# A gated recurrence inside a network stage: running totals in two sets, a head's steps one slot sooner, TensorE's small products in the middle of a slot

## The chip, the core and the metric

One Trainium2 chip, one NeuronCore in use. The kernel is one launch that computes a whole network block: eight feed-forward layers and four token mixers on 256 tokens of width 1024, in float32. The metric is the device time of that launch in microseconds, the median of several runs; lower is better. Engines: TensorE (PE) multiplies matrices into PSUM, VectorE (DVE), ScalarE (ACT) and GpSimd (POOL) work on elements, and SyncE's queue (SP) issues the loads of weights. Each engine runs its own list of instructions in order, and semaphores tie the lists together.

## The reference

The change touches one mixer, the gated linear recurrence (`hgrn`), which follows the first feed-forward layer. It has 8 heads of 128 key and 128 value channels. Cut to what matters:

```python
q, f, i, g = split(h @ w_in)
log_f = logaddexp(log(lb), log1p(-lb) + log_sigmoid(f))
k = -expm1(log_f);  q = silu(q);  v = i
# per head, over chunks of the 256 tokens, with a state carried on:
cum    = cumsum(log_f)                              # running totals over time
scores = einsum('td,tsd,sd->ts', q, exp(cum[t] - cum[s]) if s <= t, k)
out    = scores @ v + (q * exp(cum)) @ state
# after all heads
o = rms(out, out_gain) * silu(g)
x = x + o @ w_out
```

## The kernel before

Weights come in float32 and are split in two parts, a high one (`whi`, a ScalarE copy, line 1273) and a low one (`wlo`, a VectorE subtraction, line 1683), so that three fast products make one exact product. A *slot* is one weight tile of 1024 x 256: two halves, each loaded by SP into `raw`, split by ScalarE and then by VectorE two slots ahead of its use, and then 48 matmuls on TensorE. `first_half_done` and `slot_done` tell the other engines that a half or the whole of a slot's weights is free.

The recurrence has 16 slots and then 4 *out slots* (the product with `w_out`). Heads go in pairs, called units, u = 0 to 3. Slots 3u, 3u+1 and 3u+2 make q, f and v of unit u (j = 0, 1, 2); slots 12 to 15 make the output gates (j = 3). All engines run the same count of ticks t = 0 to 19; the order of the work in each tick is written out by hand for each engine. `HG_START` gives each head a tick, and its steps follow at fixed offsets from it:

- j = 1: VectorE evacuates f into `hg_raw` and clamps it; ScalarE makes the gates in a row of Exp and Ln (lines 1350 to 1458, and two Ln with `hg_lf`, line 1413, at the head of the next tick).
- VectorE makes the running totals with a scan (`hg_c`, line 1878) and a second table (`hg_ck`, line 1883), in the tick after the unit's last slot.
- offset 0: POOL makes 13 differences of these tables in `hg_E` (lines 2218, 2219), a set of 8 levels.
- offset 1: ScalarE exponentiates them (`decays`, lines 1365 to 1369).
- offset 2: VectorE multiplies them with the queries (`queries`, line 1809).
- offset 3: TensorE makes the scores (52 small products, lines 930 to 941) into three banks, and VectorE moves them under a mask into `hg_P` (lines 1833 to 1837).
- offset 4: TensorE multiplies probabilities and values (lines 913 to 915); ScalarE squares and copies the result.
- offset 5: TensorE sums the squares (line 902); ScalarE makes the norm (lines 1376, 1378), VectorE applies it (line 1844).

After a unit's second head POOL applies the output gate, ScalarE and VectorE split the result in two parts (lines 1381, 1816), and the out slots use it. TensorE does the steps of offsets 3 to 5 in `late(t)`, after the products of slot t, in the order norm, probabilities, scores. In slots 8, 9 and 10 it also makes a bias table for a later layer (line 971), one bank that ScalarE copies away (line 1466) in the next tick.

`split_high` for slot t+2 waits for TensorE's halves of slot t, and `split_low` for `split_high`; both stand at fixed places in the tick.

Of the kernel before, what the change touches and what calls it, by code (L numbers as in the profile page):

```python
# [25 lines left out]
P = 128  # L26
T = 256
# [105 lines left out]
def build_program(nc, io, upto=None):  # L133
# [96 lines left out]
    aux_in = sb("aux_in", [P, P], F32, spare)  # L230
    spare.close()
# [190 lines left out]
    hg_E = sb("hg_E", [P, 2, LEVELS, T], F32, region)  # L422
# [27 lines left out]
    HG_BIAS_BANK = 6  # L450
    HG_BIAS = 8
    HG_NORM = 2 * A_HEADS

    HG_START = (3, 4, 6, 7, 9, 10, 12, 13)
# [16 lines left out]
    def hg_gate(u):  # L471

        return hg_exp[2 * (u % 2)]
# [279 lines left out]
    def _(pe):  # L753
# [133 lines left out]
        def hgrn():  # L887
# [3 lines left out]
            def early(t):  # L891
                if t == 3:
                    pe.wait_ge(aux_ready, 1)

            def late(t):
# [20 lines left out]
                for hd in hg_heads(t, 3):  # L916
# [6 lines left out]
                    for half in range(2):  # L923
                        for level in range(LEVELS - 2):
                            for n in range(2):
                                at0 = P * level + P // 2 * half + HALF_BLOCK // 2 * n
                                block = P * half + HALF_BLOCK * n
                                E = hg_E[:, hd % 2, level, block:block + HALF_BLOCK]
# [9 lines left out]
                        E = hg_E[:, hd % 2, LEVELS - 2, P * half:P * (half + 1)]  # L938
                        nc.tensor.matmul(hg_all[0:HALF_BLOCK, at0:at0 + HALF_BLOCK], E[:, 0:HALF_BLOCK], E[:, HALF_BLOCK:P],
                                         start=True, stop=True, tile_position=(0, 0))  # L940
                    nc.tensor.matmul(hg_all[:, HG_CROSS:HG_CROSS + P], hg_E[:, hd % 2, LEVELS - 1, 0:P], hg_E[:, hd % 2, LEVELS - 1, P:T],
                                     start=True, stop=True).then_inc(hg_S, 1)

            for t in range(HG_TICKS):
                n = st["base"] + t
                if t < HG_QFI and t % 3 == 2:
                    value_products(n, n // 2, n % 2, "k8", xg_hi, xg_lo, st["fill"] + t, t % 2)
                elif t < HG_SLOTS:
                    products(n, n // 2, n % 2, "k8", xg_hi, xg_lo, st["fill"] + t, t % 2,
                             wait_x=(xg_ready, g_before[e]) if t == 0 else None, mid=lambda: early(t))  # L950
                else:
                    if t == HG_SLOTS:
                        pe.wait_ge(hg_oln, sum(start + 5 < HG_SLOTS for start in HG_START))
                        pe.wait_ge(bias_copied, GROUPS)
                    out_slot("hgrn_out", t - HG_SLOTS, hg_oT, 0, lambda: late(t))
                    continue
# [7 lines left out]
                late(t)  # L964
                if 0 <= t - HG_BIAS < GROUPS:
                    g = t - HG_BIAS
# [290 lines left out]
    def _(act):  # L1257
# [86 lines left out]
        def hgrn():  # L1344
# [52 lines left out]
            for t in range(HG_TICKS):  # L1397
# [8 lines left out]
                if t < HG_SLOTS:  # L1406
                    u, j = hg_slot(t)
                    n = st["base"] + t
                    if j == 2:
                        act.wait_ge(hg_s, 3 * u + 2)  # L1410
                        for a in range(2):
                            hd, cols = 2 * u + a, slice(T * a, T * (a + 1))
                            lf = nc.scalar.activation(hg_exp[1][:, cols], hg_exp[1][:, cols], ACT.Ln, scale=oml[:, hd:hd + 1], bias=lb[:, hd:hd + 1])
                        lf.then_inc(hg_lf, 1)
                    if t == 0:
                        split_high(*ahead_of(st, 0, 0), (0,))
                        stage_norm("hgrn")
                    split_high(n + 2, (n + 2) // 2, n % 2, kinds[n + 2], (0, 1) if t else (1,))
# [10 lines left out]
                    if j == 0:  # L1429
                        sigmoid_exp(3 * u + 1, hg_exp[0][:, :], hg_exp[0][:, :], -1.0)  # L1430
                    if j == 1:
                        if u:
                            act.wait_ge(hg_cum, u)
                            act.wait_ge(hg_ckd, 2 * u)
                        sigmoid_exp(3 * u + 2, hg_exp[1][:, :], hg_raw[1][:, :], -1.0)
                        sigmoid_exp(3 * u + 3, hg_exp[2][:, :], hg_raw[1][:, :], 1.0)
# [4 lines left out]
                    late(t)  # L1441
                    if j == 0:
                        sigmoid_end(3 * u + 1, hg_exp[0][:, :])
                    if j == 1:
                        sigmoid_end(3 * u + 2, hg_exp[1][:, :])
                        if u == 0:
                            act.wait_ge(lb_ready, 7)
                            nc.scalar.activation(ln_oml[:, :], lbt[:, 3, :], ACT.Ln).then_inc(hg_ln, 1)
                            act.wait_ge(hg_ln, 1)
                        if u > 1:  # L1450
                            act.wait_ge(hg_S, 2 * u - 2)
                        act.wait_ge(hg_e, 3 * u + 3)
                        nc.scalar.activation(hg_exp[2][:, :], hg_exp[2][:, :], ACT.Ln, bias=ones[:, 0:1]).then_inc(hg_l, 1)
                        act.wait_ge(hg_l, 3 * u + 3)
                        for a in range(2):
                            cols = slice(T * a, T * (a + 1))
# [856 lines left out]
```

## Time and profile before

| what | value |
| --- | --- |
| time, median of 3 runs | 2198.93 us (2197.81 to 2199.12) |
| profiled execution, time | 2199.38 us |
| profiled execution, span of the trace | 2197.6 us |
| PE, DVE, ACT, POOL busy | 97%, 73%, 59%, 26% of the span |
| the recurrence with its out slots | first product at 200.1, last ended and next layer's first at 376.8 us |

The span is what the trace covers from its first to its last instruction; the time also has what lies around it, 1.78 us in this execution. A row of a timeline gives the start, the duration, the engine, the line of the kernel, the operation, and what it writes and reads; rows of one line that stand together are merged, with their count behind an x. In brackets stand the idle time of that engine just before and the work that ended it. A duration includes the pipeline's fill and drain, so instructions that follow each other overlap a little in the rows: what a step takes on its engine is read from the start of one row to the start of the next.

### The profile page before, as it was taken

The numbers are of one execution on the slowest core, as the hardware profiler recorded it, in microseconds if no ns is written. First come the engines' busy times: TensorE is split into PE (matmuls) and PEld (weight loads), VectorE is DVE, ScalarE is ACT, GpSimd is POOL, SyncE is SP. The second block draws the span as 40 slices with busy tenths as digits, with TensorE's granted clock in tenths as the row PEclk, the third lists the DMA queues.
The fourth block names the chain that finished last, engine by engine and source line by source line (L and its number), as shares of the span: only waits on it lengthen the run. The fifth ranks groups of instructions, "written<-read, shape, count | busy, mean of one in ns | idle before, by whom it ended". The sixth has DMA issues, their size and how long they took to land.

```text
span 2197.6 us, 39614 instructions
## 1 busy us (share of the span) xinstructions
PE 2142.5 (97%) x14203; PEld 1931.8 (88%) x14203; DVE 1596.7 (73%) x1899; ACT 1301.5 (59%) x1801; POOL 572.6 (26%) x450
## 2 busy tenths in 40 slices
PE   8999888999999999999999999999999999999998
PEld 7889878888888899999888888899888888888887
DVE  7876777886787676666887688554887688677874
ACT  5664755665665466655665466454665466456663
POOL 3421542341342000000342144000342144122430
PEclk9999999999999999999999999999999999999999
DMA  6665446666567554544567466544566566634663
GB/s 207 192 202 168 147 156 217 198 199 195 164 194 227 156 171 151 158 148 156 158 194 223 149 193 211 167 149 135 172 191 206 165 191 195 189 114 144 191 217 99
DMA packets 371157, 387.92 MB, mean 177 GB/s; under 512 B 11334, under 2 KB 366031, under 8 KB 371056
## 3 DMA queue, kind: packets, MB, share of 16 engines
q1 hardware_dynamic: 357104, 369.14, 53.9%
q10 hardware_dynamic: 13952, 17.41, 2.5%
q8 instruction: 66, 1.08, 0.2%
q14 instruction: 35, 0.29, 0.0%
HBM read 376.02 MB, written 10.49 MB: 176 GB/s over the span
## 4 chain that ended last, share of the span: by engine, by line
PE 87%; DVE 7%; ACT 4%; issue 1%; POOL 0%; DMA 0%; ACTq 0%; DVEq 0%
PE ps L816 43%; PE ps L817 23%; PE ps L770 3%; PE ps L771 3%; PE ps L772 3%; DVE wlo L1683 1%; PE ps L791 1%; DVE xg L1701 1%; PE ps L792 1%; PE ps L793 1%; PE ps L860 1%; PE ps L862 1%; PE ps L861 1%; ACT whi L1273 1%; PE ps L1001 1%
## 5 line engine op out<-in xcount | busy, mean ns | idle before, releaser
L1683 DVE TENSOR_TENSOR wlo<-raw,whi 128x1024 fp32r<-128x1024 f32 (+2 forms) x652 | 880.3, 1361 | 159.3 <-ACT whi L1273 158.2
L816 PE MATMUL ps<-xg,whi 128*128 128x512 f32 x2816 | 981.6, 392 | 5.3 <-DVE wlo L1683 2.0
L1273 ACT ACTIVATE whi<-raw 128x1024 fp32r<-128x1024 f32 (+2 forms) x652 | 720.8, 1113 | 201.1 <-PE ps L817 131.5
L817 PE MATMUL ps<-xg,wlo 128*128 128x256 f32 x2816 | 794.6, 282 | 0.0
L816 PEld LDWEIGHTS ps<-xg,whi 128*128 128x128 f32 x2816 | 529.3, 188 | 118.9 <-DVE xg L1701 3.3
L817 PEld LDWEIGHTS ps<-xg,wlo 128*128 128x128 f32 x2816 | 533.1, 189 | 0.2
L816 PE MATMUL ps<-hT,whi 128*128 128x512 f32 x1408 | 488.5, 390 | 0.0
L817 PE MATMUL ps<-hT,wlo 128*128 128x256 f32 x1408 | 397.1, 282 | 0.0
L816 PEld LDWEIGHTS ps<-hT,whi 128*128 128x128 f32 x1408 | 264.3, 188 | 55.4
L817 PEld LDWEIGHTS ps<-hT,wlo 128*128 128x128 f32 x1408 | 266.2, 189 | 0.0
L2177 POOL TENSOR_TENSOR gate_r<-gate,r 128x512 f32<-128x512 f32 x88 | 189.6, 2154 | 288.7 <-DVE gate L1761 288.7
L770 PE MATMUL ps<-xg,whi 128*128 128x256 f32 x576 | 165.5, 287 | 1.9 <-ACT hg_v L1426 1.3
L771 PE MATMUL ps<-xg,whi 128*128 128x256 f32 x576 | 161.4, 280 | 0.0
L772 PE MATMUL ps<-xg,wlo 128*128 128x256 f32 x576 | 161.1, 280 | 0.0
L2182 POOL TENSOR_TENSOR hT<-h,hT 128x512 f32 x88 | 117.2, 1331 | 159.8 <-ACT hT L1326 159.8
L2180 POOL TENSOR_TENSOR gate_s<-gate_r,gate_s 128x512 f32<-128x512 f32 x88 | 114.9, 1306 | 154.8 <-ACT gate_s L1320 154.8
L1315 ACT ACTIVATE gate_e<-gate 128x512 f32<-128x512 f32 x88 | 55.7, 633 | 137.2 <-DVE gate L1761 137.2
L1779 DVE SCALAR_TENSOR_TENSOR x<-ps,x 128x512 f32<-128x512 f32 x32 | 22.1, 691 | 157.6 <-PE ps L817 157.6
L1765 DVE TENSOR_SCALAR gate_e<-gate_e 128x512 f32<-128x512 f32 x88 | 129.6, 1472 | 5.6 <-ACT gate_e L1315 5.6
L2169 POOL TENSOR_TENSOR acc<-acc,sq 128x512 f32<-128x512 f32 x13 | 18.2, 1402 | 376.8 <-ACT sq L1285 376.8
L770 PEld LDWEIGHTS ps<-xg,whi 128*128 128x128 f32 x576 | 108.9, 189 | 5.7 <-issue 2.8
L771 PEld LDWEIGHTS ps<-xg,whi 128*128 128x128 f32 x576 | 108.9, 189 | 0.8 <-issue 0.5
(268 smaller groups left out, 2992.5 us busy)
## 6 DMA issues: line engine op xcount, KB each, us to landing
raw<-in_ffn_w_in SPq DMA_DIRECT2D x352, 512.0 KB, 3.5
raw<-in_ffn_w_out SPq DMA_DIRECT2D x64, 768.0 KB, 4.7
raw<-in_ffn_w_out SPq DMA_DIRECT2D x64, 640.0 KB, 4.7
raw<-in_w_kv SPq DMA_DIRECT2D x48, 512.0 KB, 3.6
raw<-in_a_w_in SPq DMA_DIRECT2D x32, 512.0 KB, 4.5
raw<-in_b_w_q SPq DMA_DIRECT2D x24, 512.0 KB, 3.6
raw<-in_sb_w_qkv SPq DMA_DIRECT2D x24, 512.0 KB, 4.0
bias_by_distance<-bias_rows ACTq DMA_DIRECT2D x12, 768.0 KB, 6.3
```

Of the source, the lines that this page charges most:

```text
L770: nc.tensor.matmul(out, whi[:, par, w], hi[:, k, :], start=k == 0 and m == 0, stop=False)
L771: nc.tensor.matmul(out, whi[:, par, w], lo[:, k, :], start=False, stop=False)
L772: mm = nc.tensor.matmul(out, wlo[:, par, w], hi[:, k, :], start=False, stop=k == total - 1 and m == 1)
L816: nc.tensor.matmul(out, whi[:, par, w], both, start=first and k == 0, stop=False)
L817: mm = nc.tensor.matmul(out[:, 0:T], wlo[:, par, w], both[:, 0:T], start=False, stop=last and k == total - 1)
L1273: nc.scalar.activation(whi[:, par, off:off + size], raw[:, 2 * par + half, :size], ACT.Copy).then_inc(hi_done, 1)
L1315: nc.scalar.activation(gate_e[:, :], gate[:, :], ACT.Exp, scale=-1.0).then_inc(gate_exp, 1)
L1683: nc.vector.tensor_tensor(wlo[:, par, off:off + size], raw[:, 2 * par + half, :size], whi[:, par, off:off + size].bitcast(F32), ALU.subtra ...
L1765: nc.vector.tensor_scalar(gate_e[:, :], gate_e[:, :], EXP_MAX, 1.0, ALU.min, ALU.add).then_inc(gate_den, 1)
L2177: nc.gpsimd.tensor_tensor(pair(gate_r[:, :]), pair(gate[:, :]), r_of(e), ALU.mult).then_inc(gr_done, 1)
L2180: nc.gpsimd.tensor_tensor(gate_s[:, :], gate_r[:, :], gate_s[:, :], ALU.mult).then_inc(gs_done, 1)
L2182: nc.gpsimd.tensor_tensor(hidden(i, 1), pair(h[:, :]), hidden(i, 0).bitcast(F32), ALU.subtract).then_inc(hT_ready, 1)
```

## The change

The running totals are made in place: the scan reads and writes `hg_c`, which holds the logarithms before, and `hg_ck` holds what was the third `hg_exp`. Both have two sets, one for each of two units in flight; `hg_E` has three sets in place of two. Room comes from the mask, which moves to a region that is free in this stage, from `hg_rms`, which takes part of `newton`, and from a shorter `hg_keep`. The scan is done for each head of 256 tokens, in the tick of the unit's own third slot. `HG_START` is one lower for each head. TensorE runs `late(t)` between the two halves of slot t. Bias products are in slots 8, 10 and 12. On ScalarE the whole row of gates stands in the tick j = 1, ahead of the high parts of the second half of slot t+2; in all other ticks both high parts come first. On VectorE the copies of the even heads come after the odd head's queries and ahead of the low parts, those of the odd heads after the low parts.

The core of the diff (other lines put the new sets and names in place of the old):

```diff
+    hg_mask = sb("hg_mask", [P, LEVELS - 1, P], F32, spare)
...
+    HG_DEEP = 3
     hg_raw = [sb(f"hg_raw{n}", [P, 2 * T], F32, region) for n in range(2)]
-    hg_exp = [sb(f"hg_exp{n}", [P, 2 * T], F32, region) for n in range(3)]
+    hg_exp = sb("hg_exp", [P, 2 * T], F32, region)
...
-    hg_c = sb("hg_c", [P, 2 * T], F32, region)
-    hg_ck = sb("hg_ck", [P, 2 * T], F32, region)
+    hg_c = sb("hg_c", [P, 2, 2 * T], F32, region)
+    hg_ck = sb("hg_ck", [P, 2, 2 * T], F32, region)
...
-    hg_E = sb("hg_E", [P, 2, LEVELS, T], F32, region)
+    hg_E = sb("hg_E", [P, HG_DEEP, LEVELS, T], F32, region)
...
-    hg_rms = sb("hg_rms", [P, T], F32, region)
-    hg_mask = sb("hg_mask", [P, LEVELS - 1, P], F32, region)
     hg_oT = [sb(f"hg_oT{n}", [P, KC, T], F32R, region) for n in range(2)]
-    hg_keep = sb("hg_keep", [P, 2 * T], F32, region)
+    hg_keep = sb("hg_keep", [P, T], F32, region)
     region.close()
+    hg_rms = newton[:, 0, :]
...
+    HG_BIAS_AT = (8, 10, 12)
     HG_BIAS = 8
     HG_NORM = 2 * A_HEADS
 
-    HG_START = (3, 4, 6, 7, 9, 10, 12, 13)
+    HG_START = (2, 3, 5, 6, 8, 9, 11, 12)
...
-        return hg_exp[2 * (u % 2)]
+        return hg_ck[:, 0, :] if u % 2 else hg_exp[:, :]
...
-            def early(t):
+            def late(t):
                 if t == 3:
                     pe.wait_ge(aux_ready, 1)
-
-            def late(t):
                 for hd in hg_heads(t, 5):
...
-                    value_products(n, n // 2, n % 2, "k8", xg_hi, xg_lo, st["fill"] + t, t % 2)
+                    value_products(n, n // 2, n % 2, "k8", xg_hi, xg_lo, st["fill"] + t, t % 2, mid=lambda: late(t))
                 elif t < HG_SLOTS:
                     products(n, n // 2, n % 2, "k8", xg_hi, xg_lo, st["fill"] + t, t % 2,
-                             wait_x=(xg_ready, g_before[e]) if t == 0 else None, mid=lambda: early(t))
+                             wait_x=(xg_ready, g_before[e]) if t == 0 else None, mid=lambda: late(t))
...
-                late(t)
-                if 0 <= t - HG_BIAS < GROUPS:
-                    g = t - HG_BIAS
+                if t in HG_BIAS_AT:
+                    g = HG_BIAS_AT.index(t)
...
-                    c, ck, E = hg_c[:, hg_cols(hd)], hg_ck[:, hg_cols(hd)], hg_E[:, hd % 2, :, :]
+                    c, ck, E = hg_c[:, hd // 2 % 2, hg_cols(hd)], hg_ck[:, hd // 2 % 2, hg_cols(hd)], hg_E[:, hd % HG_DEEP, :, :]
                     act.wait_ge(hg_ckd, hd + 1)
-                    if hd > 1:
-                        act.wait_ge(hg_S, hd - 1)
+                    if hd >= HG_DEEP:
+                        act.wait_ge(hg_S, hd - HG_DEEP + 1)
...
-                    if j == 2:
+                    if t % 3 == 2:
+                        decays(t - 1)
+                    if t == 0:
+                        split_high(*ahead_of(st, 0, 0), (0,))
+                        stage_norm("hgrn")
+                    else:
+                        split_high(n + 2, (n + 2) // 2, n % 2, kinds[n + 2], (0,))
+                    if j != 1:
+                        split_high(n + 2, (n + 2) // 2, n % 2, kinds[n + 2], (1,))
+                    late(t)
+                    if j == 0:
+                        sigmoid_exp(3 * u + 1, hg_exp[:, :], hg_exp[:, :], -1.0)
+                        sigmoid_end(3 * u + 1, hg_exp[:, :])
+                    if j == 1:
+                        c, ck = hg_c[:, u % 2, :], hg_ck[:, u % 2, :]
+                        sigmoid_exp(3 * u + 2, c, hg_raw[1][:, :], -1.0)
+                        sigmoid_exp(3 * u + 3, ck, hg_raw[1][:, :], 1.0)
+                        sigmoid_end(3 * u + 2, c)
+                        if u == 0:
+                            act.wait_ge(lb_ready, 7)
+                            nc.scalar.activation(ln_oml[:, :], lbt[:, 3, :], ACT.Ln).then_inc(hg_ln, 1)
+                            act.wait_ge(hg_ln, 1)
+                        if u > 1:
+                            act.wait_ge(hg_S, 2 * u - 2)
+                        act.wait_ge(hg_e, 3 * u + 3)
+                        nc.scalar.activation(ck, ck, ACT.Ln, bias=ones[:, 0:1]).then_inc(hg_l, 1)
+                        act.wait_ge(hg_l, 3 * u + 3)
+                        for a in range(2):
+                            hd, cols = 2 * u + a, slice(T * a, T * (a + 1))
+                            ex = nc.scalar.activation(hg_k[:, u % 2, cols], ck[:, cols], ACT.Exp, scale=-1.0, bias=ln_oml[:, hd:hd + 1])
+                        ex.then_inc(hg_s, 1)
                         act.wait_ge(hg_s, 3 * u + 2)
                         for a in range(2):
                             hd, cols = 2 * u + a, slice(T * a, T * (a + 1))
-                            lf = nc.scalar.activation(hg_exp[1][:, cols], hg_exp[1][:, cols], ACT.Ln, scale=oml[:, hd:hd + 1], bias=lb[:, hd:hd + 1])
+                            lf = nc.scalar.activation(c[:, cols], c[:, cols], ACT.Ln, scale=oml[:, hd:hd + 1], bias=lb[:, hd:hd + 1])
                         lf.then_inc(hg_lf, 1)
-                    if t == 0:
-                        split_high(*ahead_of(st, 0, 0), (0,))
-                        stage_norm("hgrn")
-                    split_high(n + 2, (n + 2) // 2, n % 2, kinds[n + 2], (0, 1) if t else (1,))
+                        split_high(n + 2, (n + 2) // 2, n % 2, kinds[n + 2], (1,))
                     if j == 2:
                         act.wait_ge(slot_done, n + 3)
                         act.wait_ge(evac_done, st["fill"] + t + 2)
...
                     if j == 3:
-                        sigmoid_exp(HG_QFI + u + 1, hg_gate(u)[:, :], hg_gate(u)[:, :], -1.0)
-                    if t == HG_START[0] + 1:
+                        sigmoid_exp(HG_QFI + u + 1, hg_gate(u), hg_gate(u), -1.0)
+                        sigmoid_end(HG_QFI + u + 1, hg_gate(u))
+                    if t % 3 == 0:
                         decays(t)
...
+                    if t - 1 in HG_BIAS_AT:
+                        g = HG_BIAS_AT.index(t - 1)
...
-            def late(t):
-                if t != HG_GATE[-1]:
-                    split_outputs(t)
+            def copies(t):
...
-                if t != HG_START[0] + 2:
-                    queries(t)
+
+            def late(t):
+                if t != HG_GATE[-1]:
+                    split_outputs(t)
...
                     if j != 2:
                         raw_in = hg_raw[(0, 1, None, u % 2)[j]][:, :]
                         dve.wait_ge(slot_done, n + 3)
...
                         if j == 1:
                             nc.vector.tensor_scalar(raw_in, raw_in, GATE_MAX_IN, -GATE_MAX_IN, ALU.min, ALU.max).then_inc(hg_d, 2)
                         else:
-                            nc.vector.tensor_scalar((hg_exp[0] if j == 0 else hg_gate(u))[:, :], raw_in, -GATE_MAX_IN, None, ALU.max).then_inc(hg_d, 1)
-                    if t == HG_START[0] + 2:
-                        queries(t)
+                            nc.vector.tensor_scalar(hg_exp[:, :] if j == 0 else hg_gate(u), raw_in, -GATE_MAX_IN, None, ALU.max).then_inc(hg_d, 1)
+                    else:
+                        c, ck = hg_c[:, u % 2, :], hg_ck[:, u % 2, :]
+                        dve.wait_ge(hg_lf, u + 1)
+                        if u == 0:
+                            dve.wait_ge(hg_kept, 2)
+                        for a in range(2):
+                            cols = slice(T * a, T * (a + 1))
+                            op = nc.vector.tensor_tensor_scan(c[:, cols], hg_keep[:, :], c[:, cols], 0.0, ALU.mult, ALU.add)
+                        op.then_inc(hg_cum, 1)
+                        dve.wait_ge(hg_s, 3 * u + 3)
+                        dve.wait_ge(hg_cum, u + 1)
+                        for a in range(2):
+                            hd, cols = 2 * u + a, slice(T * a, T * (a + 1))
+                            nc.vector.scalar_tensor_tensor(ck[:, cols], ck[:, cols], ln_oml[:, hd:hd + 1], c[:, cols],
+                                                           ALU.subtract, ALU.add).then_inc(hg_ckd, 1)
+                    queries(t)
+                    if t % 3 == 2:
+                        copies(t)
                     split_low(n + 2, (n + 2) // 2, n % 2, kinds[n + 2], (0, 1) if t else (1,))
+                    if t % 3 != 2:
+                        copies(t)
...
+                    queries(t)
+                    copies(t)
```

## Rows read from the trace of the kernel before

**Rows 1.** Stretches: length, busy us of PE, PEld, DVE, ACT, POOL; clock, DMA, GB/s.

```profile
200.10:376.80 176.70, 154.12 (x1534) 146.49 (x1533) 130.58 (x256) 113.85 (x193) 67.69 (x120) 0.95 0.53 169
...
257.00:263.50 6.50, 6.25 (x70) 5.83 (x71) 5.30 (x14) 3.09 (x7) 0.34 (x2) 0.50 0.31 96
296.30:301.10 4.80, 4.76 (x17) 3.68 (x18) 0.00 (x0) 0.97 (x2) 1.27 (x2) 0.50 0.24 88
325.00:328.40 3.40, 3.40 (x21) 3.28 (x18) 3.30 (x6) 3.37 (x9) 2.06 (x5) 0.50 0.42 102
346.80:350.00 3.20, 1.19 (x9) 0.79 (x7) 3.06 (x14) 0.00 (x0) 0.00 (x0) 1.00 0.88 200
```

**Rows 2.** Timeline of TensorE, the largest gaps (in brackets).

```profile
257.07 0.79 PE L913 MATMUL ps<-hg_P,hg_v 128*128 128x128 f32 x2 [5.32 <-DVE hg_P L1837]
...
281.24 0.91 PE L971 MATMUL ps<-onehot,rbx 33*128 33x384 f32 x2 [1.51 <-ACT bias_rows L1466]
...
296.34 1.64 PE L971 MATMUL ps<-onehot,rbx 33*128 33x384 f32 x2 [5.30 <-ACT bias_rows L1466]
...
323.23 0.31 PE L930 MATMUL ps<-hg_E,hg_k 128*64 128x32 f32 x4 [2.12 <-DVE hg_E L1809]
```

**Rows 3.** Timeline of TensorE, slot 3's start and the steps around slot 9.

```profile
218.97 0.36 PE L770 MATMUL ps<-xg,whi 128*128 128x256 f32 x1 [0.55 <-DVE wlo L1683]
...
269.41 0.38 PE L913 MATMUL ps<-hg_P,hg_v 128*128 128x128 f32 x2
...
270.17 0.91 PE L971 MATMUL ps<-onehot,rbx 33*128 33x384 f32 x2
271.00 0.39 PE L770 MATMUL ps<-xg,whi 128*128 128x256 f32 x1
...
276.71 0.59 PE L902 MATMUL ps<-sq,cst 128*128 128x256 f32 x2
277.23 0.31 PE L930 MATMUL ps<-hg_E,hg_k 128*64 128x32 f32 x4
...
279.24 0.49 PE L941 MATMUL ps<-hg_E 128*128 128x128 f32 x2
```

**Rows 4.** Timeline of VectorE: a unit's totals, and a tick from evacuation to norm.

```profile
226.20 1.22 DVE L1878 TENSOR_TENSOR_SCAN hg_c<-hg_keep,hg_exp 128x512 f32<-128x512 f32 x1
...
228.33 0.68 DVE L1727 TENSOR_TENSOR hg_raw<-ps,r 128x512 f32<-128x512 f32 x1
...
271.89 1.70 DVE L1809 TENSOR_TENSOR hg_E<-hg_E,hg_q 128x128 f32<-128x128 f32 x8
...
276.91 0.69 DVE L1727 TENSOR_TENSOR hg_raw<-ps,r 128x512 f32<-128x512 f32 x1
...
277.97 2.35 DVE L1683 TENSOR_TENSOR wlo<-raw,whi 128x1024 fp32r<-128x1024 f32 x2
280.24 2.56 DVE L1833 COPY_PREDICATED hg_P<-hg_mask,ps 128x128 f32<-128x128 int32 x7
...
283.25 2.77 DVE L1809 TENSOR_TENSOR hg_E<-hg_E,hg_q 128x128 f32<-128x128 f32 x8
285.95 0.47 DVE L1844 SCALAR_TENSOR_TENSOR hg_out<-hg_out,aux,hg_rms 128x256 f32<-128x256 f32 x1
```

**Rows 5.** Timeline of ScalarE, the first unit's gates.

```profile
217.72 1.15 ACT L1350 ACTIVATE hg_exp<-hg_raw 128x512 f32<-128x512 f32 x2 [1.48 <-DVE hg_raw L1899]
...
220.06 0.19 ACT L1448 ACTIVATE ln_oml<-lbt 128x8 f32<-128x8 f32 x1
...
222.84 1.99 ACT L1273 ACTIVATE whi<-raw 128x1024 fp32r<-128x1024 f32 x2
```

**Rows 6.** Timelines of POOL, ScalarE and VectorE: the first head to its queries.

```profile
228.10 0.58 POOL L2219 TENSOR_TENSOR hg_E<-hg_c 128x128 f32<-128x128 f32 x1 [12.48 <-DVE hg_ck L1883]
...
237.69 0.33 ACT L1368 ACTIVATE hg_E<-hg_E 128x128 f32<-128x128 f32 x1 [2.35 <-POOL hg_E L2219]
...
239.43 3.38 DVE L1809 TENSOR_TENSOR hg_E<-hg_E,hg_q 128x128 f32<-128x128 f32 x8 [3.12 <-ACT hg_E L1369]
```

More of the change, by code:

```diff
@@ L927, in late @@
                                 block = P * half + HALF_BLOCK * n
-                                E = hg_E[:, hd % 2, level, block:block + HALF_BLOCK]
+                                E = hg_E[:, hd % HG_DEEP, level, block:block + HALF_BLOCK]
                                 keys = E if level else hg_k[:, par, first + block:first + block + HALF_BLOCK]
@@ L937, in late @@
                         at0 = P * (LEVELS - 2) + P // 2 * half
-                        E = hg_E[:, hd % 2, LEVELS - 2, P * half:P * (half + 1)]
+                        E = hg_E[:, hd % HG_DEEP, LEVELS - 2, P * half:P * (half + 1)]
                         nc.tensor.matmul(hg_all[0:HALF_BLOCK, at0:at0 + HALF_BLOCK], E[:, 0:HALF_BLOCK], E[:, HALF_BLOCK:P],
                                          start=True, stop=True, tile_position=(0, 0))
-                    nc.tensor.matmul(hg_all[:, HG_CROSS:HG_CROSS + P], hg_E[:, hd % 2, LEVELS - 1, 0:P], hg_E[:, hd % 2, LEVELS - 1, P:T],
+                    nc.tensor.matmul(hg_all[:, HG_CROSS:HG_CROSS + P], hg_E[:, hd % HG_DEEP, LEVELS - 1, 0:P], hg_E[:, hd % HG_DEEP, LEVELS - 1, P:T],
                                      start=True, stop=True).then_inc(hg_S, 1)
@@ L1444, in hgrn @@
[L1444 to L1456, printed above, removed]
-                            ex = nc.scalar.activation(hg_k[:, u % 2, cols], hg_exp[2][:, cols], ACT.Exp, scale=-1.0, bias=ln_oml[:, 2 * u + a:2 * u + a + 1])
-                        ex.then_inc(hg_s, 1)
@@ L1459, in hgrn @@
-                    if j == 3:
-                        sigmoid_end(HG_QFI + u + 1, hg_gate(u)[:, :])
-                    if t != HG_START[0] + 1:
-                        decays(t)
-                    if 0 <= t - HG_BIAS - 1 < GROUPS:
-                        g = t - HG_BIAS - 1
+                    if t - 1 in HG_BIAS_AT:
+                        g = HG_BIAS_AT.index(t - 1)
                         act.wait_ge(bias_made, g + 1)
@@ L1808, in queries @@
                     for level in range(LEVELS):
-                        op = nc.vector.tensor_tensor(hg_half(hg_E[:, hd % 2, level, :], level, 1), hg_half(hg_E[:, hd % 2, level, :], level, 1),
+                        op = nc.vector.tensor_tensor(hg_half(hg_E[:, hd % HG_DEEP, level, :], level, 1), hg_half(hg_E[:, hd % HG_DEEP, level, :], level, 1),
                                                      hg_half(q, level, 1), ALU.mult)
@@ L1870, in hgrn @@
                         dve.wait_ge(lb_ready, 7)
-                    if t % 3 == 0 and 0 < t <= HG_QFI:
-                        v = t // 3 - 1
-                        dve.wait_ge(hg_lf, v + 1)
-                        if v:
-                            dve.wait_ge(hg_dec, 2 * v)
-                        else:
-                            dve.wait_ge(hg_kept, 2)
-                        nc.vector.tensor_tensor_scan(hg_c[:, :], hg_keep[:, :], hg_exp[1][:, :], 0.0, ALU.mult, ALU.add).then_inc(hg_cum, 1)
-                        for a in range(2):
-                            hd, cols = 2 * v + a, slice(T * a, T * (a + 1))
-                            dve.wait_ge(hg_l, 3 * v + 3)
-                            dve.wait_ge(hg_cum, v + 1)
-                            nc.vector.scalar_tensor_tensor(hg_ck[:, cols], hg_exp[2][:, cols], ln_oml[:, hd:hd + 1], hg_c[:, cols],
-                                                           ALU.subtract, ALU.add).then_inc(hg_ckd, 1)
                     if j != 2:
@@ L2206, in hgrn @@
                         pool.wait_ge(hg_S, 2 * u - 2)
-                    nc.gpsimd.tensor_tensor(hg_q[:, u % 2, :], hg_raw[0][:, :], hg_exp[0][:, :], ALU.mult).then_inc(hg_qs, 1)
+                    nc.gpsimd.tensor_tensor(hg_q[:, u % 2, :], hg_raw[0][:, :], hg_exp[:, :], ALU.mult).then_inc(hg_qs, 1)
                 for hd in hg_heads(t, 0):
-                    c, ck = hg_c[:, hg_cols(hd)], hg_ck[:, hg_cols(hd)]
+                    c, ck = hg_c[:, hd // 2 % 2, hg_cols(hd)], hg_ck[:, hd // 2 % 2, hg_cols(hd)]
                     pool.wait_ge(hg_ckd, hd + 1)
-                    if hd > 1:
-                        pool.wait_ge(hg_S, hd - 1)
+                    if hd >= HG_DEEP:
+                        pool.wait_ge(hg_S, hd - HG_DEEP + 1)
                     for level in range(LEVELS - 1):
@@ L2217, in hgrn @@
                         if level:
-                            nc.gpsimd.tensor_tensor(hg_half(hg_E[:, hd % 2, level, :], level, 0), middle, hg_half(ck, level, 0), ALU.subtract)
-                        op = nc.gpsimd.tensor_tensor(hg_half(hg_E[:, hd % 2, level, :], level, 1), second, middle, ALU.subtract)
+                            nc.gpsimd.tensor_tensor(hg_half(hg_E[:, hd % HG_DEEP, level, :], level, 0), middle, hg_half(ck, level, 0), ALU.subtract)
+                        op = nc.gpsimd.tensor_tensor(hg_half(hg_E[:, hd % HG_DEEP, level, :], level, 1), second, middle, ALU.subtract)
                     op.then_inc(hg_dif, 1)
```

13 lines of the change are left out of this document (1 added, 12 removed).

## The prediction

> **What bounds the kernel now.** I read the table of stretches first, because the change touches one stage. The recurrence stage runs from 200.1 to 376.8 us, 176.7 us, and TensorE is busy for 154.1 of them, so 22.6 us are gaps [rows 1]. The change alters what TensorE waits for and not what it computes, so time can come only from these gaps and from what the clock does after them.
>
> Next I read TensorE's timeline for the gaps. The largest are 5.32 us before the first head's probability products (DVE's copies into `hg_P` come last), 5.30 and 1.51 us before bias products (ScalarE had not copied the bank), and 2.12 us before scores (DVE's queries) [rows 2]. Then the granted clock: it stands at 0.50, the 1.2 GHz level, for 6.5 us after the first 5.3 us gap, 4.8 us after the second, and from 325.0 to 328.4 us after the 2.12 us gap; a stretch of 3.2 us with 2.0 us of idle time stays at 1.00, 2.4 GHz [rows 1]. Half of the busy time at 0.50 is lost: 6.25/2 = 3.1, 4.76/2 = 2.4 and 3.40/2 = 1.7 us, together 7.2. What can be won is thus 22.6 + 7.2 = 29.8 us at most.
>
> **Prices.** A slot of products takes 5.71 us (271.00 to 276.71), half of one 2.85; a head's norm sum 0.52, its scores 2.50 (277.23 to 279.73), its probability products 0.76, a bias product 0.83 [rows 3]. On DVE: evacuating and clamping a slot 1.06 (276.91 to 277.97), a half slot's low parts 1.14 (2.27 a pair), a head's copies 3.01, its queries 2.70 with POOL's differences beside them and 1.70 without, its norm 0.47, sums and `hg_ck` of a unit 2.13 [rows 4]. On ScalarE: the gates of a unit, from the first Exp to the last Ln, 222.84 - 217.72 = 5.12, of which 0.22 falls in the first unit alone, so 4.90; a half slot's high parts 1.00 [rows 5].
>
> **What the change removes.** The bias products move to slots 8, 10 and 12, so each finds its bank copied a slot earlier; the 1.51 and 5.30 us gaps go, and the 2.4 us of clock behind the second. Two sets of `hg_c` and `hg_ck` and a third `hg_E` take away DVE's and POOL's waits for older heads; POOL's wait is hidden in any case, as its differences then end long before ScalarE takes them. In-place totals cost nothing: two scans of 256 for one of 512, in the 2.13. The smaller memset and `hg_rms` in `newton` touch nothing on the path; the mask's load is issued where it was, and SP's weight loads keep their order.
>
> **What it adds: the start.** In slot 1 ScalarE now does the gates before the second half of the high parts that slot 3 needs. The gates end at 222.84 as before, the high parts at 223.84, DVE's low parts at 224.98. TensorE starts slot 3 at 218.97 [rows 3], is at its middle at 221.82 and waits 3.2 us. Sums start at 224.98 and not 226.20 [rows 4], so POOL, ScalarE and DVE follow 1.22 us sooner [rows 6]: the first head's queries run from 238.21 to 241.59. TensorE, in the middle of slot 5 at 236.9, waits 4.7 us for them. Before, it had slot 6 done by then: the scores come about when they did, with a slot and a half less behind them.
>
> **What it adds: the loop of a unit.** Call E7 the end of slot 7, a unit's gate slot. From there to the probability products of its predecessor's even head in slot 9 everything is in line: DVE evacuates (1.06); ScalarE's gates (4.90); only then the high parts of slot 9's second half (1.00); DVE, which waits for those in order, makes their low parts (1.14), a norm (0.47), sums and `hg_ck` (2.13), the odd head's queries (2.70), and the even head's copies (3.01): 16.4 us. Beside it TensorE has slot 8 (5.71), norm (0.52), scores (2.50), bias (0.83) and half of slot 9 (2.85): 12.4 us. It waits 4.0 us, and 4.8 in slot 12, which has no bias product ahead. In mid slot nothing can pass: scores and the second half queue behind it, and DVE and ScalarE wait for slot 9's end. After the wait: 0.76 + 2.50 + 2.85 = 6.11 to E9.
>
> From E9 DVE evacuates (1.06), makes two low parts (2.27) and only then the odd head's copies (3.01): 6.34 us, against half a slot and a norm on TensorE, 3.37: a wait of 3.0. Then 0.76 + 2.85 = 3.61 to E10. A unit thus takes 16.41 + 6.11 + 6.34 + 3.61 = 32.5 us.
>
> **The sum at full clock.** After the first queries (241.59) ScalarE, busy with that head's decays until 238.2, does high parts and gates until 244.1 and high parts until 245.1; DVE low parts, sums, queries and copies until 254.1: first probability products. E6 = 254.1 + 6.11 = 260.2; E7 = 260.2 + 6.34 + 3.61 = 270.15; E10 = 270.15 + 32.47 = 302.6; E12 = 302.6 + 16.41 + 6.11 = 325.1. Slots 12 to 15 have no gates of this kind: E13 = 325.1 + 6.34 + 3.61 = 335.1; E14 = that + 2.85 + 0.52 + 2.50 + 2.85 = 343.8; then 1.06 + 1.70 + 3.01 to products and 6.11: E15 = 355.7; E16 (first out slot) = 355.7 + 6.34 + 3.61 = 365.6; three more slots and a norm, 17.65: 383.3. The last head's way from its norm to its split output lies beside one and a half slots. Before: 376.8. So 6.5 us are lost at full clock.
>
> **The clock.** The new gaps were 3.2 and 4.7 in slots 3 and 5, then 4.3, 3.0, 4.0, 3.0, 4.8, 2.1, 2.8 and 3.0. What is lost after the first two lies beside DVE's chain and is free, and eats into the 4.3. After the others TensorE's leg to the next slot end (6.11 or 3.61) is on the path. Bounds: nothing (the 3.2 us stretch with 2.0 idle kept 1.00), or whole legs at 0.50: 4 x 3.05 + 4 x 1.80 = 19.4. I go by the nearest gap. For the even heads: low stretches behind the odd heads eat 0.8 us of the next gap, so 4.3, 4.0, 4.8 and 2.8 become 1.9, 3.2, 4.0 and 2.8: three times 1.7 and once 2.4, 7.5. For the odd heads: the 2.12 us gap ended at 323.23, the clock fell 1.8 us later, which leaves (3.61 - 1.8)/2 = 0.9 of the leg; three times 2.7 (the rest of the low stretch is hidden in the next gap) and 1.7 for the last, which nothing hides. Sum 11.9.
>
> The profiled execution took 2199.38 us, 1.78 beyond its span and 0.45 over the median. 2199.38 + 6.5 + 11.9 = 2217.8; against the median 2217.3.
>
> A page speaks to one term. The Trainium skill, "SBUF — State Buffer", section "Who interferes with whom", says that a DVE operation with two SBUF inputs and a GpSimd operation lock a shared port pair, and that the loser blocks for the whole instruction. By that, eight queries could each wait for one of POOL's differences. The trace has 2.70 beside POOL and 1.70 alone, so in the rows only part of it is lost; the sum by the rule is that of the second rival.
>
> **The rivals.** *The clock holds.* If gaps of 2 to 5 us leave it at 1.00, only the 6.5 remain: 2205.4. Against: three gaps of 2.12 us and more, and three falls [rows 1, 2].
>
> *Full turns at the port.* Each of eight queries (1.70/8 = 0.21) waits for a POOL instruction of 0.58, the first of the rows [rows 6], until POOL's 13 are used: 8 x 0.79 = 6.3 rather than 2.70 in three loops, 10.8 more, 2228. It is against the 2.77 and 3.38 measured [rows 4, 6].
>
> *The gaps only move.* Lost and won cancel: 2199. For it: the new gaps sum to 35 us against 29.8 with clock before, a small difference of large sums. Against: the new gaps have a clock of their own.
>
> *The early start pays.* Place: the even heads' products. If the 16.4 us path came within 12.4 + 1.8 = 14.2, by steps that overlap more than I read, gaps would be too short to lower the clock. Left would be 8.4 at the start and eight of 1.5: 20.4 against 29.8, or 2189.5. For it: the bias gaps do go. Against: the order on DVE and ScalarE is in line, step by step.
>
> **How the numbers follow.** Chances: forecast 0.55 (its own range 2210 to 2226, the upper bound of the clock giving 2225); clock holds 0.17; full turns 0.05; cancel 0.08; early start pays 0.15. The likeliest is 2217.3. For 8 in 10 I leave out the early start and what lies above 2226, and reach down to 2202: 2205.4 less three queries at 1.70, 3.0 us. 0.2%, 4.4 us, is about what a measurement of this kernel tells from no change: faster 0.15, same 0.08, slower 0.77.
>
> **What would show it.** Right: gaps in mid slot before the probability products, about 4 us for even heads with DVE's copies last, about 3 us for odd ones; a 3 us gap in the middle of slot 3; no gap before bias products; clock at 0.50 in most units; the stage ending near 395 (376.8 + 18.4). Wrong: DVE reaching the copies before TensorE does, gaps under 2 us, clock at 1.00, or scores of the first head well before 241 us.

## The result, and the profile after

The changed kernel took 2223.58 us (median of 4 runs, 2222.87 to 2224.68) beside 2199.02 us of the kernel before on the same chip (4 runs, 2197.81 to 2202.12): 24.6 us more, a ratio of 1.011 with a 95% interval of 1.0098 to 1.0122. The profiled execution took 2223.75 us with a span of 2221.9. The forecast was 2217.3, so the direction and the range held, and the sum came out 6.3 us short.

The stretches of the changed kernel come first: the recurrence stage from TensorE's first product to the next layer's, then four stretches of it behind a wait (columns as in [rows 1]).

```profile
198.80:400.80 202.00, 165.62 (x1535) 157.61 (x1534) 131.98 (x260) 113.11 (x192) 71.82 (x120) 0.89 0.44 140
...
253.30:259.10 5.80, 5.40 (x67) 5.06 (x68) 3.11 (x3) 0.00 (x0) 5.80 (x11) 0.50 0.41 111
269.40:272.80 3.40, 3.40 (x19) 3.40 (x18) 0.00 (x0) 0.96 (x3) 0.00 (x0) 0.50 0.05 12
289.90:296.70 6.80, 4.91 (x65) 4.69 (x66) 5.07 (x9) 0.00 (x0) 6.80 (x13) 0.50 0.29 80
...
327.40:334.20 6.80, 4.50 (x61) 4.27 (x62) 5.42 (x11) 0.00 (x0) 6.80 (x13) 0.50 0.25 71
```

The stage is 202.0 us long where it was 176.7 [rows 1]: 25.3 more, so all of the loss is here. TensorE's idle time in it is 36.4 us, 13.8 more than the 22.6 before. Its busy time grew by 11.5 us although it does the same work: that is the clock, 0.89 on average and 0.50, the 1.2 GHz level, in each of the four stretches behind a wait.

The waits themselves, on TensorE's timeline of the changed kernel:

```profile
223.99 0.36 PE L772 MATMUL ps<-xg,whi 128*128 128x256 f32 x1 [3.25 <-DVE wlo L1680]
...
240.50 0.31 PE L930 MATMUL ps<-hg_E,hg_k 128*64 128x32 f32 x4 [3.43 <-DVE hg_E L1806]
...
253.70 0.80 PE L913 MATMUL ps<-hg_P,hg_v 128*128 128x128 f32 x2 [3.56 <-DVE hg_P L1832]
...
268.83 0.49 PE L913 MATMUL ps<-hg_P,hg_v 128*128 128x128 f32 x2 [3.30 <-DVE hg_P L1832]
...
291.79 0.80 PE L913 MATMUL ps<-hg_P,hg_v 128*128 128x128 f32 x2 [5.27 <-DVE hg_P L1832]
...
306.72 0.62 PE L913 MATMUL ps<-hg_P,hg_v 128*128 128x128 f32 x2 [3.31 <-DVE hg_P L1832]
...
329.70 0.58 PE L913 MATMUL ps<-hg_P,hg_v 128*128 128x128 f32 x1 [5.29 <-DVE hg_P L1832]
...
344.47 0.80 PE L913 MATMUL ps<-hg_P,hg_v 128*128 128x128 f32 x2 [2.29 <-DVE hg_P L1832]
...
364.18 0.49 PE L913 MATMUL ps<-hg_P,hg_v 128*128 128x128 f32 x2 [3.09 <-DVE hg_P L1832]
...
378.40 0.62 PE L913 MATMUL ps<-hg_P,hg_v 128*128 128x128 f32 x2 [2.13 <-DVE hg_P L1832]
```

The two gaps before bias products in [rows 2] have gone. In their place stand one wait in slot 3, one for the first head's scores, and one before the probability products of each of the eight heads, every one of them for DVE. The first head's was there before, at 5.32 us [rows 2].

Why DVE is late for the third head (5.27 us) is read from its own timeline, from slot 7's evacuation to the copies:

```profile
274.17 0.69 DVE L1724 TENSOR_TENSOR hg_raw<-ps,r 128x512 f32<-128x512 f32 x1 [5.40 <-PE ps L774]
...
276.93 1.22 DVE L1680 TENSOR_TENSOR wlo<-raw,whi 128x1024 fp32r<-128x1024 f32 x1
281.38 1.23 DVE L1680 TENSOR_TENSOR wlo<-raw,whi 128x1024 fp32r<-128x1024 f32 x1 [3.24 <-ACT whi L1272]
282.52 0.48 DVE L1841 SCALAR_TENSOR_TENSOR hg_out<-hg_out,aux,newton 128x256 f32<-128x256 f32 x1
282.92 1.27 DVE L1892 TENSOR_TENSOR_SCAN hg_c<-hg_keep,hg_c 128x256 f32<-128x256 f32 x2
...
285.09 3.63 DVE L1806 TENSOR_TENSOR hg_E<-hg_E,hg_q 128x128 f32<-128x128 f32 x8
288.65 2.55 DVE L1828 COPY_PREDICATED hg_P<-hg_mask,ps 128x128 f32<-128x128 int32 x7
...
291.30 0.43 DVE L1832 COPY_PREDICATED hg_P<-cst,ps 128x256 f32<-128x256 int32 x1
```

and from ScalarE's:

```profile
275.43 0.63 ACT L1349 ACTIVATE hg_c<-hg_raw 128x512 f32<-128x512 f32 x1 [4.74 <-DVE hg_raw L1882]
...
279.32 1.08 ACT L1442 ACTIVATE hg_c<-hg_c,lb,oml 128x256 f32<-128x256 f32 x2
280.31 1.04 ACT L1272 ACTIVATE whi<-raw 128x1024 fp32r<-128x1024 f32 x1
```

Read from start to start: 1.26 us to the gates, 4.88 of gates, 1.07 of high parts, 1.14 of low parts, 0.40 for the norm, 2.17 of totals, 3.56 of queries, 3.14 of copies, together 17.62. DVE stands still for 3.24 us in the middle of it, for high parts that ScalarE holds back behind its gates.

### The profile page after: what moved, and what is told of

It reads as the page before. It is cut to its first block, busy times and chain, and to the rows that moved or that the text cites. A ratio compares the mean times of both kernels' runs of the same rounds, so it can differ in the third digit from the quotient of the medians.

```text
span 2221.9 us, 39606 instructions
## 1 busy us (share of the span) xinstructions
PE 2154.1 (97%) x14203; PEld 1942.6 (87%) x14203; DVE 1598.4 (72%) x1903; ACT 1300.6 (59%) x1801; POOL 576.6 (26%) x450
## 4 chain that ended last, share of the span: by engine, by line
PE 87%; DVE 7%; ACT 3%; issue 1%; POOL 0%; DMA 0%; ACTq 0%; DVEq 0%
PE ps L818 43%; PE ps L819 23%; PE ps L772 3%; PE ps L773 3%; PE ps L774 3%; DVE wlo L1680 1%; DVE xg L1698 1%; PE ps L862 1%; PE ps L793 1%; ACT whi L1272 1%; PE ps L863 1%; PE ps L864 1%; PE ps L795 1%; PE ps L794 1%; DVE hg_P L1828 1%
```

## The experiments

The first four each take one piece out of the line in the middle of the slot. Beside them the kernel before took 2199.59 us.

**Odd heads' copies ahead of the low parts.**

```diff
-                    if t % 3 == 2:
-                        copies(t)
+                    copies(t)
                     split_low(n + 2, ...)
-                    if t % 3 != 2:
-                        copies(t)
```

> The changed kernel, but VectorE makes the odd head's copies ahead of the two low parts of its tick. Queue theory (copies are late only because 2.35 us of low parts stand ahead of them): the four odd waits of 3.30, 3.31, 2.29 and 2.13 us in mid slot each lose 2.27 us, 9.0 us together, and the clock stays up behind them, which gives 0.9 us for three and 1.7 us for the last: 2223.6 - 13.4 = 2210 us. Rival, the low parts are what slot t+2 waits for: the odd waits go but gaps of about 2 us come up at the start of a slot, and the time stays within 3 us of 2223.6.

Measured: 2209.26 us, ratio 1.0044 (1.0027 to 1.006), 14.3 us less than the changed kernel. TensorE's timeline with this order:

```profile
266.51 0.49 PE L913 MATMUL ps<-hg_P,hg_v 128*128 128x128 f32 x2 [1.05 <-DVE hg_P L1832]
287.93 0.80 PE L913 MATMUL ps<-hg_P,hg_v 128*128 128x128 f32 x2 [5.29 <-DVE hg_P L1832]
300.74 0.49 PE L913 MATMUL ps<-hg_P,hg_v 128*128 128x128 f32 x2 [1.06 <-DVE hg_P L1832]
```

The odd heads' 3.30 and 3.31 us become 1.05 and 1.06, shorter by about the two low parts (2.27) that stood ahead of the copies; the even head's wait stays at 5.29. The even and the odd heads' lines are thus paid for one by one.

**High parts ahead of the gates in a unit's gate slot.**

```diff
-                    if j != 1:
-                        split_high(..., (1,))
+                    split_high(..., (1,))
                     late(t)
...
                         lf.then_inc(hg_lf, 1)
-                        split_high(..., (1,))
```

> The changed kernel, but ScalarE makes the high parts of the second half of slot t+2 ahead of the gates, as in its other ticks. Line theory: VectorE no longer waits for them behind the gates, so the scan starts when the gates end, 2.6 us sooner per unit and 2.2 us sooner at the start; the 3.25 us wait in the middle of slot 3 goes, but the first scores come no more than 2 us sooner; the even waits of 5.27 and 5.29 us become 2.7, that of 3.56 us stays in part; with 1 us of clock for each: about 2223.6 - 10 = 2213 us. Rival, the gates are what is late and lose by standing later: the scan starts no sooner and the time stays within 3 us of 2223.6.

Measured: 2215.81 us, ratio 1.0073 (1.0056 to 1.009), 7.8 us less. The even heads' waits fall from 5.27 and 5.29 to 3.87 and 3.88 and the first head's from 3.56 to 1.36; the odd ones stay at 3.31 and 3.30. The even waits are 1.4 us shorter and not the expected 2.6, which ScalarE's row of the first gate shows:

```profile
269.74 0.63 ACT L1349 ACTIVATE hg_c<-hg_raw 128x512 f32<-128x512 f32 x1
```

It stands 2.31 us behind the start of the evacuation (267.43) and not 1.26, because the high parts wait for the slot's end, and the norm and the copies of the odd head's result, which had been done before it, now stand behind them and ahead of the gates. The wait in the middle of slot 3 is gone, but TensorE waits 1.92 us at the start of slot 4 instead.

**The head's work back at the slot's end**, all else as changed.

```diff
-  products(..., mid=lambda: late(t))
+  products(...)
...
+  late(t)
   if t in HG_BIAS_AT:
```

> The changed kernel, but TensorE does norm, probabilities and scores after a slot's products and not between its halves; all else stays as changed. Cover theory: each step has a whole slot ahead of it, 2.85 us more, so odd waits of 3.3 us and even waits of 5.3 us fall to under 1 and to about 1 to 2.4 us, the clock stays up in the loops, and the stage ends some 30 to 40 us sooner: 2182 to 2192 us, faster than the kernel before. Rival, the line on VectorE and ScalarE sets the instants whatever TensorE does beside it: the time stays within 5 us of 2223.6.

Measured: 2191.89 us (5 runs, 2190.46 to 2196.55), ratio 0.9969 (0.9955 to 0.9983): 31.7 us less than the changed kernel and less than before. Its timeline of TensorE:

```profile
225.32 0.39 PE L772 MATMUL ps<-xg,whi 128*128 128x256 f32 x1 [3.15 <-DVE wlo L1681]
...
255.01 0.79 PE L913 MATMUL ps<-hg_P,hg_v 128*128 128x128 f32 x2 [5.25 <-DVE hg_P L1833]
...
284.70 0.49 PE L913 MATMUL ps<-hg_P,hg_v 128*128 128x128 f32 x2 [1.98 <-DVE hg_P L1833]
```

Half a slot of products, 2.85 us, now lies beside DVE's line before each wait, and behind the first head's no wait reaches 2 us. The first head's own wait is longer than in the changed kernel, 5.25 us for 3.56, as the scores ahead of it hardly wait any more (0.39 us for 3.43).

**POOL's differences of an even head held** until DVE has done the odd head's queries.

```diff
                     pool.wait_ge(hg_ckd, hd + 1)
+                    if hd and hd % 2 == 0:
+                        pool.wait_ge(hg_qd, hd)
```

> The changed kernel, but POOL starts the differences of an even head only after the queries of the odd head before. Port theory: those queries take 1.7 us and not 3.6, so three even heads' copies come 1.9 us sooner, 5.8 us, and the shorter waits keep 1 to 2 us of clock each: 2213 to 2216 us. Rival, the queries are slow for another reason, or POOL then comes late: they keep 3.6 us, or the exponentials wait for POOL, and the time stays within 3 us of 2223.6.

Measured: 2217.78 us, ratio 1.0083 (1.0066 to 1.0099), 5.8 us less. DVE's timeline, the same place as above:

```profile
281.40 1.70 DVE L1806 TENSOR_TENSOR hg_E<-hg_E,hg_q 128x128 f32<-128x128 f32 x8
283.02 2.57 DVE L1828 COPY_PREDICATED hg_P<-hg_mask,ps 128x128 f32<-128x128 int32 x7
...
286.02 2.84 DVE L1680 TENSOR_TENSOR wlo<-raw,whi 128x1024 fp32r<-128x1024 f32 x2
```

With POOL silent the eight queries take 1.70 us rather than 3.63. That happens in three loops: 3 x 1.93 = 5.8, as much as the whole gain. The agreement is in part chance: two of the odd heads' waits grew, 3.30 to 3.89 and 2.29 to 2.73 us, while what the falls of the clock lose (busy time times one less the clock) went from 19.4 us to 16.8.

The next four were timed against 2197.96 us.

**The bias products alone**, in the kernel before: only `HG_BIAS_AT = (8, 10, 12)` and its two uses.

> The kernel before with nothing but the bias products moved to slots 8, 10 and 12. Theory: its gaps of 1.51 and 5.30 us before bias products go, and with the second the 2.4 us that the clock lost behind it: 2199.0 - 9.2 = about 2190. Rival: DVE and ScalarE were the ones that stood behind TensorE there, the wait comes back at the next product, and the time stays at 2199.

Measured: 2190.89 us (5 runs, 2188.32 to 2192.18), ratio 0.996 (0.9945 to 0.9974), 7.1 us less than before. The two gaps are gone and no other has taken their place: TensorE's idle time in the stage is 15.7 us (169.21 less 153.49 busy) for 22.6.

```profile
200.17:369.38 169.21, 153.49 (x1534) 146.42 (x1533) 130.97 (x256) 113.47 (x192) 68.83 (x120) 0.96 0.55 176
```

Of the 9.2 us some 1.7 came back as clock: behind a wait of 1.82 us before products at 339.98 it stood at 0.50 to 0.70 from 342 to 346 us, where a wait of 1.80 in the same place of the kernel before (348.86) had left it at 1.00. This gains about as much as the version with the head's work at the slot's end (7.7): in that one the second set of totals and the earlier steps together add nothing that can be told from zero.

**All three orders, still in mid slot.**

> The changed kernel with three orders mended at once (odd heads' copies ahead of the low parts, the second half's high parts ahead of the gates, POOL's differences of an even head held until the odd head's queries are done), while the head's TensorE work stays in mid slot. Theory: the waits stand in line one behind the other, and each order shortens another part of the line, so the gains measured one by one (14.3, 7.8 and 5.8 us) add: 2223.6 - 27.9 = about 2196. Rival: they overlap, since behind the shortest of these waits TensorE waits for the next thing that comes late, and the sum stays short: about 2205.

Measured: 2194.80 us (10 runs), ratio 0.998 (0.997 to 0.999). The gains add: the median is 28.8 us below the changed kernel's, and the three single ones, taken the same way, sum to 27.9. Set against before of the same runs, 24.6 us over it have become 3.2 under it, 27.7 in all, and the three single gains sum to 29.6.

**All three orders and the end of the slot.**

> The same three orders, with the head's TensorE work put back behind the slot's products. Theory: with half a slot more beside DVE's line, the remaining waits of 2 to 5 us fall under 2 us and the clock stays up: 2182, below the 2191.9 of the version with the end of slot alone. Rival: at the end of the slot the line of DVE is already covered except for the first head's, so the orders have nothing left to give, or the odd heads' earlier copies only move the low parts behind the next slot: 2190 to 2193.

Measured: 2176.28 us (4 runs, 2174.56 to 2177.61), ratio 0.9896 (0.9879 to 0.9912): 21.7 us less than before, 5.7 better than expected. Its row of stretches, and then its timeline of TensorE:

```profile
198.00:360.00 162.00, 154.75 (x1580) 147.69 (x1579) 139.93 (x266) 119.22 (x201) 82.39 (x123) 1.00 0.61 196
```

```profile
227.29 0.36 PE L772 MATMUL ps<-xg,whi 128*128 128x256 f32 x1 [1.91 <-DVE wlo L1679]
240.22 0.31 PE L930 MATMUL ps<-hg_E,hg_k 128*64 128x32 f32 x4 [1.42 <-DVE hg_E L1805]
250.63 0.49 PE L913 MATMUL ps<-hg_P,hg_v 128*128 128x128 f32 x2 [2.25 <-DVE hg_P L1831]
```

The first of the rows is the start of slot 4: slot 3 runs from 219.54 without a wait in its middle. After the first head's 2.25 us only one wait of 0.66 is left, and the clock is 1.00 throughout. The stage lasts from 200.66 to 353.70 us, 153.0 rather than 176.7.

**The waits filled with extra products**, in the changed kernel, to hold the clock up and let every wait end as late as it does.

```diff
+  if t < HG_SLOTS:
+      for _ in range((28, 22, 44, 22, 44, 22, 24, 16)[hd]):
+          nc.tensor.matmul(ps[:, t % 2, 0:T], xg_lo[:, 0, 0:P], xg_lo[:, 0, :], start=False, stop=False)
   pe.wait_ge(hg_sm, LEVELS * (hd + 1))
```

> The changed kernel with extra products of TensorE ahead of each wait for probabilities (16 to 44 of 128 x 256 a head, up to and including slot 15), which fill the wait and use nothing that is late. They add a product of low parts into the slot's sums, so the sums are not the reference's by a small amount. Theory of the clock: the waits stay as they are and the clock no longer falls behind them, so the 11.9 us that the prediction put on the path for it come back: about 2212. Rival: what is lost at the lower clock lies beside DVE's line, and the next wait takes up whatever is won: about 2223.

Measured: 2209.53 us (4 runs, 2209.28 to 2209.63), ratio 1.0048 (1.0031 to 1.0065). Stretches of it, then two rows of its TensorE:

```profile
246.00:265.00 19.00, 18.81 (x200) 18.36 (x199) 15.03 (x30) 8.47 (x15) 13.90 (x27) 1.00 0.34 99
266.00:300.00 34.00, 33.34 (x352) 31.68 (x352) 23.36 (x50) 20.00 (x37) 14.09 (x27) 1.00 0.30 92
300.00:350.00 50.00, 49.20 (x523) 46.55 (x523) 33.43 (x77) 32.16 (x58) 18.44 (x30) 1.00 0.53 174
```

```profile
288.03 0.49 PE L916 MATMUL ps<-hg_P,hg_v 128*128 128x128 f32 x2
...
365.87 0.49 PE L916 MATMUL ps<-hg_P,hg_v 128*128 128x128 f32 x2 [2.13 <-DVE hg_P L1835]
```

DVE's last copy for the head at 288.03 ends at 287.98, so TensorE starts as soon as its input is there, as without the filler; for the other filled heads it starts 0.05 to 0.2 us behind the copy. What differs is the clock, and the loss falls from 24.6 to 11.6 us: the clock behind these waits costs 13.0 of it (14.1 from median to median). Two falls stay, behind the waits that have no filler in slots 3 and 5: the clock is 0.53 from 224.2 to 227.8 us and again from 241.2 to 244.8.

The last two split the best version, beside 2199.66 us of before.

**End of slot with the high parts ahead of the gates alone.**

> The changed kernel with the head's TensorE work at the end of the slot and of the three orders the high parts ahead of the gates alone. Theory: that order shortens the wait in slot 3 (3.15 us in the version with the end of slot alone, 1.91 with all three orders) and the 5.25 us before the first probability products (2.25), and takes the clock's fall behind them; the waits of 1 to 2 us for later heads stay: 2191.9 - 1.2 - 3.0 - 2.4 = about 2185. Rival: the three orders are worth nothing one by one at the end of the slot, since each leaves another thing late by as much: 2189 to 2192.

Measured: 2181.85 us, ratio 0.9918 (0.9902 to 0.9935), 17.8 us less than before, 10.1 beyond the end of slot alone. A wait of 1.91 us is there as expected, but at the start of slot 4: the one in the middle of slot 3 is gone. The wait before the first products falls only to 4.22, not to 2.25.

**End of slot with the other two orders.**

> The complement: work at the end of the slot, copies of odd heads ahead of the low parts and POOL's differences held, but the high parts behind the gates. Theory: the 5.25 us gap before the first products stays with its fall of the clock, the later waits of 1.98, 0.99, 1.88 and 1.91 us go: 2191.9 - 6.8 = about 2185. Rival: without the high parts the rest gives nothing, 2189 to 2192, or it gives nearly all, 2178.

Measured: 2183.87 us, ratio 0.9927 (0.991 to 0.9943), 15.8 us less, 8.1 beyond. That the 5.25 us gap would stay was wrong: it is 3.14, since holding POOL's differences also shortens the odd head's queries that stand ahead of these copies on DVE (in mid slot the same edit took that wait from 3.56 to 1.61). Each half gives 8 to 10 us; together they give 14.0 (21.7 less 7.7), so they overlap by some 2 to 4 (2.5 if the medians are compared directly).

## Why the prediction was right, and what it sized wrongly

**The bias gaps go.** Right; alone it is worth 7.1 of the 9.2 us put down to it.

**The start.** The wait in slot 3 was put at 3.2 and is 3.25. The scores' wait was put at 4.7 and is 3.43: the clock fell in slot 3 (0.55 from 225.0 to 228.8 us), TensorE came to slot 5 later by 1.7 us, and the wait shrank by about as much. The prediction had said that this part is free, and the rows bear it out: from the stage's first product to the scores it is 41.70 us (240.50 - 198.80), and by the prediction's instants 41.49 (241.59 - 200.10).

**The loop of a unit.** The mechanism and nearly every term held: 17.62 us of line against 16.41, and TensorE's share before its wait 12.35 (274.17 to 291.79, less 5.27) against 12.4. The term that was mis-sized is the odd head's queries: 2.70 from [rows 4], where POOL's differences stood beside only a part of them; here they stand beside all eight, 3.56. The first head's 3.38 in [rows 6] was the nearer row, as POOL works throughout it. The trace of the kernel before also has a later head's queries with POOL at work beside most of them, at nearly the full price:

```profile
319.56 3.61 DVE L1809 TENSOR_TENSOR hg_E<-hg_E,hg_q 128x128 f32<-128x128 f32 x8
```

A full turn of POOL for every query, the second rival, would have made it 6.3 us; the row of the changed kernel shows (3.63 - 1.70)/8 = 0.24 us lost a query.

**The sum at full clock.** Put at 6.5, measured 11.6 with the waits filled. In that kernel a unit runs from slot 7's evacuation at 270.35 to slot 10's at 304.55, 34.2 us for 32.47: the line 17.68 for 16.41, then 6.21 for 6.11, 6.54 for 6.34 and 3.77 for 3.61. Over the start and two more loops like it, three sets of queries at 0.89 (281.26 to 284.85 is 3.59, for 2.70) are 2.7 of the missing 5.1; the small terms of a unit, 34.2 - 32.47 - 0.89 = 0.8, give about two more. The small rest was not traced.

**The clock.** Put at 11.9 with bounds of 0 and 19.4, measured 13.0. The trace has ten stretches at 0.50 to 0.55, and what they lose, busy time times one less the clock, is 19.4 us over all (that this equals the upper bound is chance). So some 6.4 of it lay beside DVE's line: 1.7 in each of the two falls that the filled kernel keeps, if these are free as the start shows, and 3.0 of the other 16.0. Working by legs, with what the next wait takes up subtracted, was the right way, but the legs cost more than was put down: in the middle unit the even head's takes 8.42 us (291.79 to 300.21) where the filled kernel needs 6.21, the odd head's 5.35 (306.72 to 312.07) where it needs 3.77. That is 2.2 and 1.6 us for the 1.7 to 2.4 and 0.9 of the prediction. The odd leg is the one that was mis-sized: the prediction let the clock fall 1.8 us behind the wait, as after the 2.12 us gap, and here it stands at 0.50 within 0.3 us of the wait's end.

**The rivals.** *The clock holds* is refuted by every stretch shown and priced by the filler. *The gaps only move* fails on both terms: TensorE's idle time is up by 13.8 us, and its busy time by 11.5. *The early start pays* asked for a line under 14.2 us, and no single edit in mid slot got there: with all three orders in mid slot the kernel is only 3.2 us under before, and bias products alone do better (7.1). What turns the sign is where TensorE waits. In mid slot it waits with half a slot still to do, at the end with that half behind it: 31.7 us between two kernels that differ in nothing else.

What stays open is whether the second set of totals is needed for the best version; it was not tried with the old buffers.

## What to carry to other kernels

An operation placed sooner on the waiting engine starts no sooner if its input is the end of a line on two other engines; add up that line from event to event, against what the waiting engine has left to do beside it, before moving the wait. Where engines work in order, look for an instruction that is not on the line but stands in it (weight splits ahead of copies, gates ahead of weight splits): here two reorderings and the hold on POOL were together worth 27.7 us in mid slot, more than the change had cost. Price a short operation beside each engine that the rows show to slow it, for the overlap that the new order will have and not the one that the old trace shows.

## What the runs showed of the hardware

POOL and DVE slow each other in both directions: eight queries take 1.70 us alone and 3.63 beside POOL's differences. Where DVE makes low parts instead, a pair takes 2.76 us from start to start (286.02 to 288.78, the kernel with held differences) rather than 2.27 [rows 4], and two of POOL's differences, 0.40 to 0.59 otherwise, take 1.40 and 1.38.

```profile
286.01 0.42 POOL L2223 TENSOR_TENSOR hg_E<-hg_c,hg_ck 128x128 f32<-128x128 f32 x1
286.38 1.40 POOL L2224 TENSOR_TENSOR hg_E<-hg_c 128x128 f32<-128x128 f32 x1
287.74 1.38 POOL L2223 TENSOR_TENSOR hg_E<-hg_c,hg_ck 128x128 f32<-128x128 f32 x1
```

These rows are POOL's timeline in the kernel that holds its differences back. They are about as long as a low part: here POOL does seem to wait for DVE's whole instruction. The Trainium skill, "SBUF — State Buffer", section "SBUF: two separate sides", has it so: of a DVE operation with two SBUF inputs and a GpSimd operation that reads SBUF, the one that starts first holds the shared pair for its whole instruction, and the other is blocked.

In the other direction, what the queries lose grows with the length of POOL's operation. In the last experiment eight queries stand beside four operations of POOL on 128x512 (1.34 to 1.36 us each) and take 6.30 us, 4.6 more than alone and 1.15 for each of the four; the rows are DVE's and the first of POOL's:

```profile
317.95 6.30 DVE L1807 TENSOR_TENSOR hg_E<-hg_E,hg_q 128x128 f32<-128x128 f32 x8
```

```profile
318.25 1.34 POOL L2202 TENSOR_TENSOR hg_g<-hg_raw,hg_exp 128x512 f32<-128x512 f32 x1
```

So the second rival was right that a query can wait for a turn of POOL, and too dear for the differences of 128x128.

The same wait need not cost the same clock. Before the last head's products both the changed kernel (378.40) and the filled one (365.87) idle for 2.13 us; behind it the first runs at 0.50 from 378.6 to 382.0 us, the second at 1.00:

```profile
378.60:382.00 3.40, 3.40 (x17) 3.40 (x17) 1.77 (x4) 1.60 (x3) 0.00 (x0) 0.50 0.74 272
```

```profile
366.00:370.00 4.00, 4.00 (x35) 4.00 (x36) 2.62 (x4) 1.96 (x4) 0.00 (x0) 1.00 0.67 257
```

The best version's 2.25 us also left the clock at 1.00, and the kernel with the bias products alone saw it fall behind 1.82 us where the kernel before, at the same products and after 1.80, did not. What differs is what stands around the wait; the rows here do not say which part of that decides. A gap's length alone did not price the clock.
